# A rope rotation inside a projection: TensorE product against four GpSimd multiplications of 32 partitions

## The diff under test

`rotA` and its two products per tile go, and with them DVE's multiplication by the sines. POOL first turns the sign of the sine table on partitions 32 to 63 and 96 to 127. Then, for each of the five tiles, it multiplies each 32 partitions of the tile by the same 32 partitions of the sine table and writes the product 32 partitions away (`quarter ^ 32`) in `turned_sin`. DVE multiplies by the cosines and adds. `rope_step` counts two steps per tile, not three. On DVE, the gate steps now stand ahead of `rope`.

```
+        sines_in, sines_turned = sem("rope1_sines"), sem("rope1_sines_turned")
...
@@ in_sp
             sp.dma_start(cos_1, a["rope"][:, 0, :]).then_inc(tables_in, 16)
-            sp.dma_start(sin_1, a["rope"][:, 1, :]).then_inc(tables_in, 16)
+            sp.dma_start(sin_1, a["rope"][:, 1, :]).then_inc(sines_in, 16)
...
                     if n == 0:
-                        sp.wait_ge(rope_step, 3 * len(ROPED))
+                        sp.wait_ge(rope_step, 2 * len(ROPED))
...
@@ in_pe
-            def rotate(n):
-                t = ROPED[n]
-                pe.wait_ge(raw_copied, t + 1)
-                if n:
-                    pe.wait_ge(rope_step, 3 * n - 2)
-                for hf in range(2):
-                    tok = slice(hf * HALF, (hf + 1) * HALF)
-                    mm = nc.tensor.matmul(down[0][:, tok], rotA[:, :], cbuf[:, t % 4, tok], start=True, stop=True)
-                mm.then_inc(rotated, 1)
...
                 product(pe, up[t % 2], At(t))
-                if 2 <= t <= 6:
-                    rotate(t - 2)
...
@@ in_act
-                    act.wait_ge(rope_step, 3 * n + 6)
+                    act.wait_ge(rope_step, 2 * n + 4)
...
@@ in_dve, rope(r)
                 if r == 0:
-                    dve.wait_ge(tables_in, 32)
-                else:
-                    dve.wait_ge(rope_step, 3 * r)
-                dve.wait_ge(rotated, r + 1)
-                nc.vector.tensor_tensor(turned_sin, down[0][:, :], sin_1, ALU.mult).then_inc(rope_step, 1)
+                    dve.wait_ge(tables_in, 16)
+                dve.wait_ge(rotated, 4 * r + 4)
                 nc.vector.tensor_tensor(c, c, cos_1, ALU.mult).then_inc(rope_step, 1)
-                dve.wait_ge(rope_step, 3 * r + 2)
+                dve.wait_ge(rope_step, 2 * r + 1)
                 nc.vector.tensor_tensor(c, c, turned_sin, ALU.add).then_inc(rope_step, 1)
...
-                if 2 <= t <= 6:
-                    rope(t - 2)
                 if t == 2:
                     gates_first()
                 if t == 3:
                     gates_scans()
                 if t == 4:
                     gates_exponents()
+                if 2 <= t <= 6:
+                    rope(t - 2)
...
@@ in_pool
+            pool.wait_ge(sines_in, 16)
+            for quarter in (32, 96):
+                rows_ = slice(quarter, quarter + 32)
+                nc.gpsimd.tensor_scalar(sin_1[rows_, :], sin_1[rows_, :], -1.0, 0.0, ALU.mult, ALU.add).then_inc(sines_turned, 1)
+            pool.wait_ge(sines_turned, 2)
+
+            def rotate(r):
+
+                t = ROPED[r]
+                pool.wait_ge(raw_copied, t + 1)
+                if r:
+                    pool.wait_ge(rope_step, 2 * r)
+                for quarter in (0, 32, 64, 96):
+                    src, dst = slice(quarter, quarter + 32), slice(quarter ^ 32, (quarter ^ 32) + 32)
+                    nc.gpsimd.tensor_tensor(turned_sin[dst, :], cbuf[src, t % 4, :], sin_1[src, :], ALU.mult)\
+                      .then_inc(rotated, 1)
+                pool.wait_ge(rotated, 4 * r + 4)
+
+            rotate(0)
...
+            rotate(1)
+            rotate(2)
             query(0)
             pool.wait_ge(g_dve, 8)
             pool.dma_start(rows_dram, row_a).then_inc(rows_stored, 16)
+            rotate(3)
             query(1)
+            rotate(4)
             query(2)
```

More of the change, by code:

```diff
@@ L145, in block_kernel @@
         pairF = sb("pairF", [P, P])
-        rotA = sb("rotA", [P, P])
         rotB = sb("rotB", [P, P])
@@ L520, in _ @@
                 ch = Chain(pool, s_pool, pool_n)
-                for m in (par_in, identF, onesF, pairF, rotA, rotB, causal, selF, band):
+                for m in (par_in, identF, onesF, pairF, rotB, causal, selF, band):
                     ch.step(nc.gpsimd.memset(m[tuple([slice(None)] * len(m.shape))], 1.0 if m is onesF else 0.0))
@@ L536, in _ @@
                     ch.link(nc.gpsimd.memset(pairF[64 * b:64 * b + 64, 64 * b:64 * b + 64], 1.0))
-                for m, h in ((rotA, 32), (rotB, 16)):
+                for m, h in ((rotB, 16),):
                     v = m[:, :].rearrange("k (g s j) -> k g s j", s=2, j=h)
@@ L582, in _ @@
                 pe.sem_inc(used, RING)
-                pe.wait_ge(s_pool, 11)
+                pe.wait_ge(s_pool, 10)
                 pe.wait_ge(s_c, 16)
@@ L1204, in in_pool @@
         def in_pool(pool):
+            pool.wait_ge(sines_in, 16)
[14 more added lines that the diff above has]
+            rotate(0)
             for t in range(2):
                 if t == 0:
-                    pool.wait_ge(rope_step, 3)
+                    pool.wait_ge(rope_step, 2)
                 else:
```

## The computation

```
proj = h @ w_in
...
q_at = rope(q_at.reshape(B, S, ATT_H, ATT_HD), pos)
k_at = rope(kv_at[..., :ATT_KV * ATT_HD].reshape(B, S, ATT_KV, ATT_HD), pos)

def rope(x, pos):
    half = x.shape[-1] // 2
    inv = ROPE_THETA ** (-jnp.arange(half, dtype=jnp.float32) / half)
    ang = pos.astype(jnp.float32)[:, None] * inv[None, :]
    cos = jnp.cos(ang)[None, :, None, :]
    sin = jnp.sin(ang)[None, :, None, :]
    x1, x2 = xf[..., :half], xf[..., half:]
    return jnp.concatenate([x1 * cos - x2 * sin, x2 * cos + x1 * sin], axis=-1)
```

## The kernel as it stood

| | us |
|---|---|
| median of 3 runs | 2306.46 |
| lowest, highest | 2305.16, 2307.43 |
| span of the profiled execution | 2307.9 |

### One profiled run, no edit

How to read it: one execution, slowest core, us unless ns; L and a number is a source line. 1 busy time by engine, 2 the same in 40 slices (tenths; PEclk the granted TensorE clock), 3 DMA queues, 4 the chain that set the end, 5 groups by cost and what they waited for, 6 DMA issues and landing times. The chain is left out here.

```text
span 2307.9 us, 29073 instructions
## 1 busy us (share of the span) xinstructions
PE 2218.0 (96%) x10136; PEld 1787.9 (77%) x10136; DVE 1617.7 (70%) x2247; ACT 1089.5 (47%) x1877; POOL 795.6 (34%) x579
## 2 busy tenths in 40 slices
PE   6999998999899999999998999999999999999998
PEld 4778887686678888888876767767778888887887
DVE  6468447626999999985797379994575555556686
ACT  5232256735644444455445368882343333334533
POOL 1030024513533232342023626661274444433310
PEclk9999999999999999999999999999999999999999
DMA  9156622033133333289944230003422333339986
GB/s 348 56 174 212 203 85 64 26 128 115 45 111 101 105 101 110 81 296 394 335 165 139 72 101 19 23 5 110 145 69 98 107 101 106 101 119 320 354 277 228
DMA packets 282565, 331.82 MB, mean 144 GB/s; under 512 B 18281, under 2 KB 180409, under 8 KB 282049
## 3 DMA queue, kind: packets, MB, share of 16 engines
q1 hardware_dynamic: 279760, 322.57, 41.4%
q0 software_dynamic: 2208, 7.37, 0.9%
q10 hardware_dynamic: 465, 0.17, 0.0%
HBM read 251.11 MB, written 78.94 MB: 143 GB/s over the span
## 5 line engine op out<-in xcount | busy, mean ns | idle before, releaser
L2643 PE MATMUL ps<-sum_hi,whi 128*128 128x512 f32 x640 | 249.5, 390 | 1.0 <-DVE wlo L2809 0.7
L2645 PE MATMUL ps<-sum_hi,wlo 128*128 128x512 f32 x640 | 249.0, 389 | 0.0
L2644 PE MATMUL ps<-sum_lo,whi 128*128 128x512 f32 x640 | 249.0, 389 | 0.0
L2669 PE MATMUL ps<-sum_lo,whi 128*128 128x512 f32 x616 | 240.7, 391 | 2.0 <-ACT arena L2754 2.0
L2671 PE MATMUL ps<-sum_lo,wlo 128*128 128x512 f32 x616 | 239.7, 389 | 0.0
L2670 PE MATMUL ps<-sum_lo,whi 128*128 128x512 f32 x616 | 239.7, 389 | 0.0
L2643 PE MATMUL ps<-hhi,whi 128*128 128x512 f32 x480 | 188.3, 392 | 9.0 <-DVE cbuf L3324 3.3
L226 DVE TENSOR_TENSOR wlo<-raw,whi 128x1024 fp32r<-128x1024 f32 x56 | 78.4, 1406 | 159.6 <-ACT whi L221 159.5
L2644 PE MATMUL ps<-hlo,whi 128*128 128x512 f32 x480 | 188.2, 392 | 0.0
L2645 PE MATMUL ps<-hhi,wlo 128*128 128x512 f32 x480 | 188.0, 392 | 0.0
L1732 POOL TENSOR_TENSOR cbuf<-cbuf,attn_stats 128x1024 f32<-128x1024 f32 x80 | 151.5, 1894 | 94.0 <-DVE attn_stats L1993 94.0
(11 more groups left out here) (450 smaller groups left out, 5575.2 us busy)
## 6 DMA issues: line engine op xcount, KB each, us to landing
shared<-ffn_blocks SPq DMA_DIRECT2D x154, 256.0 KB, 5.1
lead_work<-in_w_down SPq DMA_DIRECT2D x105, 256.0 KB, 4.4
arena<-in_w_down SPq DMA_DIRECT2D x100, 256.0 KB, 4.1
raw<-in_w_up SPq DMA_DIRECT2D x36, 512.0 KB, 5.1
ffn_blocks<-chunk_work SPq DMA_DIRECT2D x66, 256.0 KB, 2.3
ffn_blocks<-lead_work SPq DMA_DIRECT2D x66, 256.0 KB, 2.3
raw<-in_w_in SPq DMA_DIRECT2D x32, 512.0 KB, 4.7
arena<-in_w_ada SPq DMA_DIRECT2D x32, 512.0 KB, 5.5
```

What stands on the lines that cost most here:

```text
L2643: nc.tensor.matmul(o, hi[:, ws], mhi, start=fresh and k == 0, stop=False, skip_group_check=True)
L2644: nc.tensor.matmul(o, hi[:, ws], mlo, start=False, stop=False, skip_group_check=True)
L2645: mm = nc.tensor.matmul(o, lo[:, ws], mhi, start=False, stop=(k == 3), skip_group_check=True)
L2669: nc.tensor.matmul(o, hi[:, ws], mhi, start=fresh, stop=False, skip_group_check=True)
```

## On the chip

The kernel needs nearly the same time, 0.37% more.

The changed kernel takes 2315.37 us (median of 8 runs, 2309.57 to 2321.10), the kernel before 2307.01 in the same comparison. The ratio is 1.0037, 95% interval 1.0024 to 1.0050: slower by 5.5 to 11.5 us. The profiled execution is the slowest of the eight, 2321.1 us, and its span is 11.0 us above that of before.

What follows compares the result with a forecast made beforehand. PE, busy 2218.0 of 2307.9 us, was taken as the bound; the POOL and DVE chain's +6.9 us, with 8.85 us of removed work in it, plus 2.8 us of low clock gave +9.7, median 2316.2, range 2297 to 2322.

Steps and rivals of the forecast that it cites:

- PE's price of a rotation: On PE's path: each of five removed rotations costs 12.65 - 10.88 = 1.77 us, 8.85 us in all.
- The price of one multiplication: On POOL: 1024 columns take 2.39 us whatever the partitions, bounds 1.89 and 2.67; four make 9.56 us per tile.
- The exclusion: Between POOL and DVE: two-input SBUF instructions of DVE wait for POOL's SBUF reads and the reverse, even on few partitions.
- The chain, 94.1 to 169.3: POOL and DVE work from tile 2's copy to tile 6's taps; product 8 starts 6.9 us later than before.
- steps 1 to 4 of my list: The chain from tile 2's copy through rotations 1 and 2, query 0, rope 2 and tile 7's split, ending at 135.1.
- steps 5 to 7: The chain's rest: rotations 3 and 4, queries 1 and 2, and tile 6's taps, from 135.1 to 169.4.
- One wait on the way: PE waits about 2.6 us for the gate rows before the turns behind tile 6, inside the wait for product 8.
- The clock behind the wait, 2.8 us: On PE in product 8: after 13 us idle, 14 instructions at clock 0.50 cost 14 x 0.2 us; bounds 0 and 3.0.
- The sum: Whole kernel: +6.9 us from the chain and +2.8 us from the clock give +9.7 us, median 2316.2.
- The rival in which the four multiplications overlap: On POOL: four run side by side, a rotation takes 2.4 to 5.6 us, time 2297.6; chance 0.25.
- Its other half: POOL and DVE: multiplications on 32 partitions do not shut out DVE, so the taps end at 152.8; same rival, chance 0.25.
- The rivals of a cheaper (1.89) and a dearer (2.67) multiplication: On POOL: 1.89 us each gives 2308.2, chance 0.13; 2.67 us each gives 2320.7, chance 0.12.

Runs made afterwards that it cites:

- e1: Changed kernel with one multiplication over 128 partitions per tile, halves not swapped, in place of four over 32: 2298.33 us, 0.9967 of the kernel before.
- e7: Kernel before without PE's rotations and rotA; ACT swaps the halves in four copies, DVE multiplies by the sines: 2296.20 us, 0.9963 of the kernel before.
- e4: Changed kernel with each POOL multiplication replaced by two memsets of about 2.4 us together, reading nothing: 2301.62 us, 0.9986 of the kernel before.
- e6: Changed kernel with rotation 4 ahead of query 1 on POOL: 2311.94 us, 1.0027 of the kernel before.
- e5: Changed kernel with POOL multiplications of 768 columns in place of 1024: 2306.64 us, 1.0009 of the kernel before.
- e2: Changed kernel with the four multiplications written to the partitions they read, halves not swapped: 2314.10 us, 1.0043 of the kernel before.
- e8: Kernel before with only DVE's order changed, gate steps ahead of rope, PE's rotations kept: 2307.05 us, 1.0007 of the kernel before.

## Afterwards

### Why the prediction came out as it did

*PE's price of a rotation, 5 x 1.77 = 8.85 us*: borne out by e1 and e7, where nothing else is late. In both, tile 7 starts 57.45 us behind tile 2, and 66.56 before: 9.1 us, of which 0.25 are quicker turns. The medians lie 7.0 and 9.8 us below the kernel before, with intervals that hold 8.85.

*The price of one multiplication, 2.39 us, the same on 32 partitions as on 128*: measured 2.42 from one to the next in a rotation with DVE silent, and 2.40 for one over 128 partitions in e1. The 2.25 us, estimated from the Trainium skill (GPSIMD Engine Reference, section 3.1), is too low for these rows.

*The exclusion*: in the changed kernel as drawn, an instruction of one engine and then one of the other. e4 shows that the wait needs it: POOL as long but not reading leaves a wait of 3.0 us, not 12.6.

*The chain, 94.1 to 169.3*: the mis-sized term. It ran from 94.58 to 167.53, 72.95 us where I had 75.2, and from the start of tile 2 product 8 is later by 85.06 - 80.42 = 4.6 us where I had +6.9. I had added full durations at every change of engine, 2.39 + 1.25 = 3.64; the rows show 3.28 to 3.40 for a DVE instruction behind a multiplication, and the first three instructions of gate step 4 start at 114.27, 117.71 and 121.04, 3.3 to 3.4 us apart. The missing time lies where the two engines alternate: steps 1 to 4 of my list took 38.9 us (94.58 to 133.45, the start of rotation 3) where I had 41.0, and steps 5 to 7 took 34.1 where I had 34.2. A reading that fits, and that no run tests, is that an instruction that waits for the other engine has part of its start behind it when the way is free. One wait on the way was also mis-sized: PE waited 0.6 us for the gate rows, not 2.6, as rope 2 was done earlier. It lies inside the wait for product 8 and changes nothing in the sum.

*The clock behind the wait, 2.8 us*: too large for this profile. Product 8 takes 12.46 us (167.53 to 179.99; ACT reads at 180.19, 0.2 behind the product's end), 1.6 above 10.88. The low level lasted for 7 instructions, not for 14. The size is not a fixed one: behind its 9.9 us of idle PE, e6 spends 2.9 us more than 10.88 on product 8, behind 6.1 us e5 spends 2.7, and behind 14.1 us e2 spends 2.0. So the term lies within its bounds of 0 and 3.0 each time, and nothing here says where.

*The sum*: +6.2 us in the stage where the two terms gave +9.7. The comparison gives +8.5 (5.5 to 11.5), close to my +9.7, but that is partly luck, since it holds some 2 us above what I read from the stage, which no run here assigns. One candidate is the stage that I compare with: it is a single profile of the kernel before, with 3.0 us of low clock in tile 7. The profile of e8 has the same work on PE and 0.1 us of it; against that stage, 88.33, the changed kernel's is 9.4 us longer, and not 6.2.

*The rival in which the four multiplications overlap* fell. By the Trainium skill (GPSIMD Engine Reference, section 2.1), each core serves its own 16 partitions and goes on when its share is done. The rows do not agree with the overlap that I had drawn from it: four instructions on four groups of 32 partitions follow one another at 2.42 us when their output is moved (changed kernel), and at 2.45 to 2.48 us in place (e2). Its other half, no exclusion for 32 partitions, fell with the 3.3 us gate instructions. The rivals of a cheaper (1.89) and a dearer (2.67) multiplication fell with the 2.42.

### What to carry to other kernels

An engine that is 37% busy over the span can still be the bound of a stage: lay out its queue there, instruction by instruction, together with the engine whose instructions exclude its own (here DVE), and compare the end with the moment at which the bound engine wants its buffer. GpSimd takes as long for 32 partitions as for 128, so an operation cut into four quarters costs four times. If work has to leave TensorE, look for an engine with idle time inside the step that does not shut out another busy one. Here that was ScalarE.

### What the runs showed beyond that

- ACT moves 32 partitions by 32, with a sign, at 1.07 us for 1024 columns (4.30 for four).
- The low clock behind the small turns is not the same each time: 14 slow instructions before, 8 in e1, e4 and e7, none in e8. It costs product 7 3.0, 1.7 to 1.8 and 0.1 us, and the stage times above contain it. Stage times that differ by less than 3 us are to be read only with it.
